# mLSTM head changes on eight cores: normaliser column stored as rows, next head's weights in four pieces, last group's transposes behind the z projection

**Profile.** The page is one execution under the profiler, slowest core; times in us unless marked ns, Lnnn a source line. Parts: engine busy times, 40 slices in busy tenths (PEclk is TensorE's granted clock), DMA queues, the critical chain, the costliest instruction groups (busy, mean ns, idle before and its releaser), DMA issues.

```text
span 972.3 us, 21122 instructions; the slowest of 8 cores (954.1 to 972.3 us)
## 1 busy us (share of the span) xinstructions
PE 821.9 (85%) x6598; PEld 493.3 (51%) x6698; DVE 610.8 (63%) x1294; ACT 516.1 (53%) x1008; POOL 255.5 (26%) x395
## 2 busy tenths in 40 slices
PE   1277999979899998888996799879987799799996
PEld 1234666555555656554654455545554456444442
DVE  4276667776666767755676567655775376666654
ACT  2268748586968769455554255525553355322221
POOL 2161020304131331425333213331343233301000
PEclk9989899999999999899999899979998899999998
DMA  9996323425284354523345423532353656847742
GB/s 166 215 237 117 59 47 89 104 75 135 90 169 92 89 105 108 155 70 118 106 103 139 68 87 99 131 100 69 106 116 91 112 135 152 196 152 97 228 153 107
DMA packets 80088, 116.40 MB, mean 120 GB/s; under 512 B 6458, under 2 KB 64350, under 8 KB 77936
## 3 DMA queue, kind: packets, MB, share of 16 engines
q1 hardware_dynamic: 69600, 88.29, 31.5%
q0 software_dynamic: 9232, 26.24, 17.1%
q10 hardware_dynamic: 1152, 0.52, 0.2%
HBM read 105.46 MB, written 35.81 MB: 145 GB/s over the span
## 4 chain that ended last, share of the span: by engine, by line
PE 59%; issue 12%; DVE 12%; ACT 7%; DMA 4%; POOL 3%; another core or an unknown queue 1%; DVEq 0%; SPq 0%; ACTq 0%; POOLq 0%
DMA arena<-xp 4%; PE bD L2236 3%; PE bA L2236 3%; PE bC L546 3%; PE bC L2236 3%; PE bB L2236 3%; PE bD L1510 3%; PE bA L546 3%; PE bD L546 2%; PE bA L1510 2%; PE bB L1510 2%; PE bB L546 2%; PE bC L1510 2%; DVE mixT L921 2%; PE bC L1546 2%
## 5 line engine op out<-in xcount | busy, mean ns | idle before, releaser
L1941 DVE SCALAR_TENSOR_TENSOR arena<-arena,gbc,bUT 128x514 f32<-128x514 f32 x60 | 44.9, 749 | 58.3 <-PE bUT L1603 58.1
L1953 DVE SCALAR_TENSOR_TENSOR arena<-arena,gbc,bUT 128x512 f32<-128x512 f32 x64 | 47.6, 743 | 48.9 <-PE bUT L1625 48.8
L492 POOL TENSOR_TENSOR arena<-arena 64x1024 bf16<-64x1024 bf16 x8 | 15.1, 1887 | 188.1 <-DVE arena L1025 188.1
L1805 ACT ACTIVATE arena<-arena 128x256 bf16<-128x256 f32 x64 | 26.7, 417 | 68.8 <-DVE arena L1946 68.1
L1466 POOL TENSOR_TENSOR mixT<-arena 128x512 bf16<-128x512 f32 (+1 forms) x40 | 38.9, 993 | 53.2 <-DVE arena L2157 53.0
L997 DVE SCALAR_TENSOR_TENSOR arena<-arena,bUT 128x128 f32<-128x128 f32 x120 | 41.6, 347 | 17.8 <-PE bUT L596 7.3
L1496 POOL TENSOR_TENSOR arena<-arena 128x4 f32<-128x4 f32 (+1 forms) x20 | 18.8, 942 | 128.3 <-DVE arena L2007 128.3
L1436 POOL CAST arena<-arena 128x512 bf16<-128x512 f32 x64 | 39.9, 623 | 43.1 <-DMA arena<-sC 42.9
L810 ACT ACTIVATE arena<-arena 128x128 bf16<-128x128 f32 x128 | 44.5, 395 | 10.6 <-DVE arena L997 7.7
L546 PE MATMUL bA<-hT,wbuf 128*128 128x512 bf16 (+1 forms) x193 | 42.8, 359 | 8.1 <-DVE hT L220 3.5
L546 PE MATMUL bC<-hT,wbuf 128*128 128x512 bf16 (+1 forms) x209 | 44.9, 351 | 5.0 <-DVE hT L220 2.4
(11 more groups left out here) (496 smaller groups left out, 2178.2 us busy)
## 6 DMA issues: line engine op xcount, KB each, us to landing
arena<-sC SPq DMA_DIRECT2D x64, 256.0 KB, 2.8
oCs<-arena SPq DMA_DIRECT2D x64, 256.0 KB, 3.1
mixT<-rsd SPq DMA_DIRECT2D x8, 1056.0 KB, 7.9
wbuf<-xp SPq DMA_DIRECT2D x16, 512.0 KB, 5.1
wbuf<-w_h POOLq DMA_DIRECT2D x12, 512.0 KB, 7.8
ohs<-arena SPq DMA_DIRECT2D x6, 1024.0 KB, 5.1
arena<-xp SPq DMA_DIRECT2D x10, 512.0 KB, 12.2
hT<-w_out POOLq DMA_DIRECT2D x8, 512.0 KB, 9.1
```

What stands on the lines that cost most here:

```text
L1941: e.scalar_tensor_tensor(out=Cst, in0=Cst, scalar=gbc[:, 4 * (j - 1) + i, hm:hm + 1], in1=U, op0=ALU.mult, op1=ALU.add)._wait_ge(s["mU_p"] ...
L1953: e.scalar_tensor_tensor(out=Cin[r % 3], in0=Cin[r % 3], scalar=gbc[:, 16 + b, hm:hm + 1], in1=bUT.rearrange("p (a b) -> p a b", a=2)[:, : ...
```

**Old kernel.**

| | us |
|---|---|
| median of 3 runs | 969.21 (968.75 to 971.53) |
| the profiled execution's own time | 973.89 |
| its span on the slowest core | 972.3 |
| spans of the 8 cores | 954.1 to 972.3 |
| TensorE matmuls busy | 821.9 (85%) |
| VectorE busy | 610.8 (63%) |
| ScalarE busy | 516.1 (53%) |
| GpSimd busy | 255.5 (26%) |

**Task.**

```python
h = _rms(x, norm_g) * (1 + scale[:, None]) + shift[:, None]
proj = jnp.dot(h, w_in) + b_in
hq, hf, hi, hz, mu, mz, mo, mi, mf = jnp.split(proj, SPLIT_IDX, axis=-1)
...
ext = jnp.concatenate([buf, mu], axis=1)
new_buf = ext[:, -(CONV_WIDTH - 1):]          # stored: ocs (samples), ocp (prompt)
xc = silu(conv(ext, conv_w) + conv_b)
q, k, v = blockdiag(xc, wq), blockdiag(xc, wk) * DH ** -0.5, blockdiag(mu, wv)
# per chunk of the mLSTM recurrence:
num = inter * (q @ C) + s @ v
den = inter * (q @ n) + sum(s)
h = num / max(|den|, exp(-m))
C_new = dec * C + k^T v                       # stored: oCp, oCs
n_new = dec * n + sum_j(wC_j k_j)             # stored: onp, ons
h_m = sigmoid(mo) * h
y_m = (_head_rms(h_m, mnorm_g) + skip * xc) * silu(mz)
...
out = x + gate[:, None] * jnp.dot(concat(y_h, y_m), w_out)
```

**Patch.**

- The prompt's normaliser n is no longer stored from the column Cst[:, :, 256] (256 elements of 4 bytes). VectorE copies the column beside the samples' normalisers, one transpose on TensorE turns 34 rows instead of 32, and two rows of 128 are stored, one head later.
- The conv rows of the samples are stored by 3 issues per head instead of 16, with strides over the tokens.
- The weights of the next head (mu and z parts, each in two halves) are loaded in four pieces over the groups of the head before. They go to the other half of wbuf and to unused columns of mixT rows 14 and 15.
- At a unit after a sample unit's front, the transposes of the last group (T) stand behind the first z projection instead of ahead of it, and the first t1 of VectorE with them.

```diff
-            early = bk and n % 5 == 0
+            early = False
             t_use = [("T", p, 0) for p in outs(it)]
             m_bank_use += t_use[:1] * early + [("mz", f, 0)] * (fr and f > 1) + (t_use[1:] if early else t_use) + [("mu", f + 1, 1)] * two
...
+        def w_place(hm, part):
+            return {(0, 0): (0, 0), (0, 1): (0, 1), (1, 0): (1, 0), (1, 1): (1, 1), (2, 0): (0, 0), (2, 1): (0, 1), (3, 0): (1, 0), (3, 1): (0, 0)}[(hm, part)]
+
+        def w_of(hm, part, k, kc):
+            hi, i = w_place(hm, part)
+            if hi:
+                c0 = k % 4 * 256 + kc * 128
+                return whi[i][:, k // 4, c0:c0 + 128]
+            return wlo[:, i, k, kc * 128:(kc + 1) * 128]
...
+        def pool_m_w(e, hm, part, half):
+            hi, i = w_place(hm, part)
+            lo = 2048 * part + 1024 * half
+            out = whi[i][:, half, :] if hi else wbuf[:, 2048 * i + 1024 * half:2048 * i + 1024 * half + 1024]
+            e.dma_start(out=out, in_=w_mz[hm][:, lo:lo + 1024]).then_inc(s["ld_wz" if part else "ld_wu"], 16)
+
+        def pool_m_w_early(e, f):
+            hm, j = f // 5, f % 5
+            if hm == 0:
+                if j == 2:
+                    e.wait_ge(s["qvh_p"], 80)
+                    pool_m_w(e, 1, 0, 0)
+                if j == 3:
+                    pool_m_w(e, 1, 0, 1)
+                    pool_m_w(e, 1, 1, 0)
+                if j == 4:
+                    pool_m_w(e, 1, 1, 1)
+            if hm == 1:
+                if j == 1:
+                    e.wait_ge(s["mz_p"], 10)
+                if j:
+                    pool_m_w(e, 2, (j - 1) // 2, (j - 1) % 2)
+            if hm == 2:
+                if j == 1:
+                    e.wait_ge(s["mz_p"], 20)
+                if j in (1, 2):
+                    pool_m_w(e, 3, 0, j - 1)
+                if j == 4:
+                    e.wait_ge(s["mu_p"], 2 * f + 2)
+                    pool_m_w(e, 3, 1, 0)
+                    pool_m_w(e, 3, 1, 1)
...
                 e.wait_ge(s["mut_v"], 2 * hm + 1)
-                for b in range(16):
-                    e.dma_start(out=ocs[b, :, hm * 256:(hm + 1) * 256], in_=mutok[b * 4 + 1:b * 4 + 4, :]).then_inc(s["st_oc"], 16)
+                for t in range(3):
+                    e.dma_start(out=ocs[:, t, hm * 256:(hm + 1) * 256], in_=mutok[t + 1:64:4, :]).then_inc(s["st_oc"], 16)
                 e.wait_ge(s["ns_v"], 4 * hm + 4)
                 for kc in range(2):
-                    e.dma_start(out=ons[:, hm, kc * 128:(kc + 1) * 128], in_=nout[kc * 16:(kc + 1) * 16, :]).then_inc(s["st_ons"], 16)
+                    e.dma_start(out=ons[:, hm, kc * 128:(kc + 1) * 128], in_=nout[kc * 17:kc * 17 + 16, :]).then_inc(s["st_ons"], 16)
+                if hm:
+                    sp_m_onp(e, hm - 1)
...
-                e.dma_start(out=onp[hm].rearrange("(kc p) -> p kc", p=128), in_=Cst[:, :, 256], allow_slow_non_contiguous=True).then_inc(s["st_oC"], 16)
+
+        def sp_m_onp(e, hm):
+            e.dma_start(out=onp[hm].rearrange("(kc p) -> kc p", kc=2), in_=nout[16:34:17, :]).then_inc(s["st_ons"], 16)
...
+                if front:
+                    pool_m_w_early(e, f)
                 if chunks:
                     pool_m_round(e, n, 2)
                 if front and j == 4 and hm < 3:
-                    e.wait_ge(s["mz_p"], 2 * f + 2)
-                    e.dma_start(out=wbuf[:, 0:4096], in_=w_mz[hm + 1]).then_inc(s["ld_wm"], 16)
...
                     if sample:
-                        e.wait_ge(s["ld_wm"], 16 * (hm + 2))
+                        e.wait_ge(s["ld_wu"], 32 * (hm + 1))
...
-                early = back and not chunks
-                if early and outs(it):
-                    pe_m_T(e, outs(it)[0])
+                early = False
+                if front and sample:
+                    e.wait_ge(s["ld_wz"], 32 * (hm + 1))
                 if front and it > 1:
                     pe_m_wide(e, "mz", f, 0, 1).then_inc(s["mz_p"])
...
+        def pe_m_ncol(e):
+            e.transpose(out=bO[0:34, 128:256], in_=ncol.rearrange("p kc b -> p (kc b)"), identity=ident32).then_inc(s["ns_p"])
...
+        def dve_m_nlast(e, bh):
+            e.wait_ge(s["C_v"], 16 * bh)
+            e.wait_ge(s["ns_p"], 3 * bh)
+            return e.tensor_copy(out=ncol[:, :, 16], in_=Cst[:, :, 256])
```

More of the change, by code:

```diff
@@ L684, in pe_h @@
                         if h == 7:
-                            e.wait_ge(s["ld_wm"], 32)
+                            e.wait_ge(s["ld_wu"], 32)
                             pe_m_wide(e, "mu", 0, 0, 0).then_inc(s["mu_p"])
@@ L702, in pe_h @@
                     if n == 38:
+                        e.wait_ge(s["ld_wz"], 32)
                         pe_m_wide(e, "mz", 0, 0, 1).then_inc(s["mz_p"])
@@ L1191, in dve_gt @@
                 e.tensor_copy(out=gtok[:, half * 512:(half + 1) * 512], in_=h_bank_of("gt", half)[0:17, :])._wait_ge(s["gt_p"], half + 1).then_inc(s["gt_v"])
-        sems("ld_wm ld_wmo ld_buf ld_n ld_C0 ld_C1 ld_C2 st_C0 st_C1 st_C2 st_oC st_ons st_oc")
+        sems("ld_wu ld_wz ld_wmo ld_buf ld_n ld_C0 ld_C1 ld_C2 st_C0 st_C1 st_C2 st_oC st_ons st_oc")
         sems("bufT_p bufT_v pz_g rm_v one_g kz_g")
@@ L1212, in build_nc @@
         Z2 = pair((2, 188))
-        nout = AR.alloc(32, (128,), F32); nob = AR.alloc(128, (2, 16), BF16); gnold = AR.alloc(128, (2, 16), F32); ncol = AR.alloc(128, (2, 16), F32)
+        nout = AR.alloc(34, (128,), F32); nob = AR.alloc(128, (2, 16), BF16); gnold = AR.alloc(128, (2, 16), F32); ncol = AR.alloc(128, (2, 17), F32)
         Cgq2 = pair((2, 257)); Cgb2 = pair((2, 257))
@@ L1264, in build_nc @@
         bufrow = shaped(mixT[0:48, 8:10, :].rearrange("p a b -> p (a b)")[:, 0:2048].bitcast(F32), 1024, (1024,), F32)
-        wmz = wbuf[:, 0:4096].rearrange("p (k s c) -> p k s c", k=8, s=2)
+        wlo = wbuf[:, 0:4096].rearrange("p (s k c) -> p s k c", s=2, k=8)
+        whi = [mixT[:, 14:16, 1024:2048], mixT[:, 14:16, 0:1024]]
         wmo = wbuf[:, 4096:6144].rearrange("p (k c) -> p k c", k=8)
@@ L1363, in pool_m_wz @@
             e.wait_ge(s["gate_p"], 70 + 10 * part)
-            e.dma_start(out=wbuf[:, 2048 * part:2048 * part + 2048], in_=w_mz[0][:, 2048 * part:2048 * part + 2048]).then_inc(s["ld_wm"], 16)
+            for half in range(2):
+                lo = 2048 * part + 1024 * half
+                e.dma_start(out=wbuf[:, lo:lo + 1024], in_=w_mz[0][:, lo:lo + 1024]).then_inc(s["ld_wz" if part else "ld_wu"], 16)
+        def pool_m_w(e, hm, part, half):
+            hi, i = w_place(hm, part)
+            lo = 2048 * part + 1024 * half
+            out = whi[i][:, half, :] if hi else wbuf[:, 2048 * i + 1024 * half:2048 * i + 1024 * half + 1024]
[25 more added lines that the diff above has]
+                    pool_m_w(e, 3, 1, 1)
         def pool_m_consts(e):
@@ L1378, in pool_m_consts @@
             e.memset(to2[1][:, :, 256:258], 0.0)
+            e.memset(ncol, 0.0)
             e.memset(mhalf, -0.5).then_inc(s["pz_g"])
@@ L1414, in sp_m @@
                 e.dma_start(out=oCp[hm].rearrange("(kc p) v -> p kc v", p=128), in_=Cst[:, :, 0:256]).then_inc(s["st_oC"], 16)
-                e.dma_start(out=onp[hm].rearrange("(kc p) -> p kc", p=128), in_=Cst[:, :, 256], allow_slow_non_contiguous=True).then_inc(s["st_oC"], 16)
+        def sp_m_onp(e, hm):
+            e.dma_start(out=onp[hm].rearrange("(kc p) -> kc p", kc=2), in_=nout[16:34:17, :]).then_inc(s["st_ons"], 16)
         def sp_m_end(e):
-            e.wait_ge(s["st_oc"], 16 * 17 * 4)
-            e.wait_ge(s["st_oC"], 128)
-            e.wait_ge(s["st_ons"], 128)
+            e.wait_ge(s["ns_v"], 18)
+            sp_m_onp(e, 3)
+            e.wait_ge(s["st_oc"], 16 * 4 * 4)
+            e.wait_ge(s["st_oC"], 64)
+            e.wait_ge(s["st_ons"], 192)
             for c in range(3):
@@ L1509, in pe_m_wide @@
             for k in range(8):
-                ins = e.matmul(bank[:, 0:T], lhsT=wmz[:, k, part, kc * 128:(kc + 1) * 128], rhs=hT[:, k, tok0:tok0 + T], start=(k == 0), stop=(k == 7))
+                ins = e.matmul(bank[:, 0:T], lhsT=w_of(hm, part, k, kc), rhs=hT[:, k, tok0:tok0 + T], start=(k == 0), stop=(k == 7))
             return ins
@@ L1674, in pe_m @@
                     pe_o_tile(e, 4)
+                    e.wait_ge(s["ns_v"], 17)
+                    e.wait_ge(s["ho_v"], 64)
+                    pe_m_ncol(e)
                 if chunks:
                     pe_m_chunk(e, n, 0)
-                early = back and not chunks
-                if early and outs(it):
-                    pe_m_T(e, outs(it)[0])
+                early = False
+                if front and sample:
+                    e.wait_ge(s["ld_wz"], 32 * (hm + 1))
                 if front and it > 1:
@@ L1699, in pe_m @@
                     e.wait_ge(s["ns_v"], 4 * bh + 3)
-                    e.transpose(out=bO[0:32, 128:256], in_=ncol.rearrange("p kc b -> p (kc b)"), identity=ident32).then_inc(s["ns_p"])
+                    pe_m_ncol(e)
```

(30 more changed lines are left out.)

**After the run.**

| | before | after |
|---|---|---|
| median, us | 970.37 (968.75 to 973.36, 4 runs) | 960.02 (959.07 to 961.44, 4 runs) |
| spans of the cores in the profiled execution | 954.1 to 972.3 | 951.7 to 958.0 |
| TensorE matmuls busy, slowest core | 821.9 | 823.8 |

A forecast was written before the change was run, and what follows sets the result against it. TensorE was taken to set the pace through the mLSTM part, its head-change waits ended by loads and small VectorE steps; terms of 5.0, 4, 3, 2 and 3 us made 17, less 7 for other cores: 960 us, range 952 to 968.

The forecast's parts named there:

- The weights: At a head change, TensorE's 3.3 and 1.7 us waits for the next head's weights vanish with piecewise loads: 5.0 us.
- The casts of the C state: TensorE's 12.2 us of waits for these casts shrink with four stores for seventeen and weights spread: 4 us gone.
- The transposes: The z projection put ahead fills TensorE's 2.2 us wait for normalised rows: 1 us at each of three head changes, 3 us.
- The remote stop: ScalarE's 3.98 us standstill behind the 4-byte column store and conv stores; if they cause it, half is freed: 2 us.
- The clock: Granted clock averaged 0.86 in the stretch at a head change; fewer stops give about 1 us a change, 3 us.
- The other cores: Other cores, ending down to 954.1 us, lack some waits, so another becomes slowest: 7 us left for that.
- The last store at the end: The last normaliser store at the kernel's end, together with extra issues on GpSimd, costs well under 1 us.

**Why the prediction was right in its time and wrong in two of its terms.**

**The main cause.** The kernel before lost its time mainly to two separate, irregular delays, which hit some cores and spared others, and the time is that of the slowest of eight. One was TensorE's wait for the next head's weights, 3.5 to 5.8 us on four of the eight cores. The other was a stop of ScalarE and VectorE, 3 to 6 us long, on three of the eight, which appeared only in kernels that store the normaliser column as 256 elements of 4 bytes. Taking away one leaves the other to set the end. By the estimated ratios, the time fell by 0.25% with the normaliser stored as rows alone (965.52 against 969.15 us), by 0.19% with the early weights alone, which is within the noise (967.43 against 969.15), and by 1.27% with both together (956.03 against 967.33). The mean core gained 3.2 us by either and 5.9 us by both; the slowest core stayed 7 to 8 us behind the mean with either alone, as before, and 2.7 us with both. The whole change gave 1.18%. The two delays are not all: before, one core had neither and still ended at 965.5 us. TensorE waited 20.2 us there for casts of the C state, 8.4 of them at once, for a state load that SyncE issued 2.2 us behind two loads of the output projection's weights.

**Time and direction.** 960 us (952 to 968) was forecast and 960.02 measured. The total is better than some of its terms: what was too much in one made up for what was too little in another.

**The weights (forecast 5.0 us).** Loading the next head's weights in pieces over the head before was to take away TensorE's wait for them. The step was right: the wait, 5.8 us on the slowest core before, is on no core after. What the forecast did not see is that this pays for the chip only together with the rows: alone it gave 0.19%, with an interval from 0.5% faster to 0.1% slower.

**The casts of the C state (forecast 4 us).** The size was right, 12.2 us of waits became 6.8 on that core, but half of the reason was wrong. The forecast blamed the weights' load, but also SyncE's sixteen conv stores with their 11.76 us of issue. Storing the conv rows by three issues alone changed nothing (968.49 against 969.15 us). Over the eight cores TensorE's wait for the casts fell from 15.4 us on average to 8.7 with the early weights alone and to 11.7 with the rows alone, but only to 13.6 with the fewer conv stores alone. The longest waits point the same way: of the 14 of 2 us or more before, eleven end 11 to 23 us behind the issue of the 1 MB load of weights, the other three follow loads of the output projection's weights, and none lies within 26 us behind the conv stores. With the early weights alone three such waits are left. So it was mainly the weights in one load that delayed the state loads. Why these waits also became shorter with the rows alone is not shown. The weights and the state loads did not share a queue, as the forecast had it: GpSimd issues the one and SyncE the other, and the profile lists them as separate queues.

**The transposes (forecast 3 us).** This step failed. The transposes had waited 2.2 us for normalised rows at a head change, and the forecast filled that with the z projection and counted 1 us a head change as won. It even named the next obstacle, the normaliser product that needs a later VectorE result, but took it as a partial one. In the trace after, that product waits 2.0 us at each head change: the wait moved from one product to the next behind the same chain of VectorE, so nothing is won. Moving the transposes alone made the kernel slightly slower, 971.47 against 969.15 us (ratio 1.0022, 1.0002 to 1.0042). The whole change without this part took 955.31 us at a ratio of 0.9867, against 0.9882 with it; that difference is within the noise.

**The remote stop (forecast 2 us, half of a 3.98 us stop of ScalarE whose releaser the profile calls remote).** This was under-sized. The suspicion of the 4-byte store was right: with the rows alone no core has such a wait, and the packets of 1 KB and more that took over 3 us, 26 to 42 a core before, become 0 or 1. It deserved a full term and more. The core that was slowest before had two such stops, and the forecast counted half of the first. TensorE stood idle 2.8 us behind the first and 4.4 us behind the second (the profile puts the first down to no engine):

```profile
553.69 0.58 PE L1533 MATMUL bA<-bc_hi,wbd_s 128*128 128x512 bf16 x1 [2.84 <-issue]
```

```profile
768.88 1.13 DVE L2045 SCALAR_TENSOR_TENSOR arena<-bA,ectok,cmask_s 128x128 bf16<-128x128 f32 x4 [5.78 <-remote]
...
770.47 0.37 PE L1591 MATMUL bO<-arena 128*128 128x257 bf16 x1 [4.35 <-DVE arena L2045]
```

In the kernel with early weights, the core with the longest single stop (5.6 us in VectorE, 5.3 in ScalarE) ended at 967.8 us, while the cores without one ended at 948.6 to 955.2; part of that distance is casts, for which this core also waited longest (13.3 us). In the four kernels that have the column store, each of the 33 waits of this kind over 1 us ended 9 to 17 us behind such a store of its core. The link from the store to the stop is shown by taking the store away: none is left on any core in the four kernels that store rows. How it works inside is not: the profile does not name the releaser, and that the engines waited for their instructions is only a guess. The Trainium skill says, in Runtime: NRT & Kernel Launch, section Instruction fetch mechanics, that engines fetch their program in blocks of 16 KiB through a DMA queue of their own. The trace agrees, with 61 packets of 16,384 B in the instruction queue before and after; from 430 us on their longest took 3.1 to 7.6 us by core before and 1.3 to 3.3 after. But in the kernel with the early weights alone one core stopped for 5.5 us while none of its instruction packets took over 1.9 us from 430 us on, so these packets alone do not explain the stop.

**The clock (forecast 3 us).** Fewer stops were to keep TensorE's granted clock up. The direction was right: in the head change's 25 us the clock rose from 0.86 to 0.93 of full speed, and over that core's whole span from 0.960 to 0.976. No run separates its share in us. With the rows alone, the four cores that still waited 4.1 to 5.3 us for weights ended at 962.2 us on average and the other four at 953.1, 9.0 us apart. Their waits for weights (4.9 against 1.0 us on average) and for casts (13.0 against 10.4) account for 6.5 us of it. The rest goes with mean clocks of 0.968 and 0.976, so an idle stretch probably costs more than itself; that the clock took all of the rest is not shown.

**The other cores (7 us taken off the sum).** In the two profiled executions the core that was slowest before gained 18.7 us (972.3 to 953.6), close to the sum of 17. But that execution of the kernel before took 973.89 us, more than any of the four that were timed (968.75 to 973.36), so its slowest core had an unlucky share of the delays. That another core would then end last, core 1 at 958.0, and that the chip would gain some 10 us, was the step that made the total right. The 7 us was a guess from the span of the quickest core, and it came out partly by luck: the forecast took the delays as one core's list to be added up, where each is a lottery over eight cores.

**The last store at the end** was forecast at well under 1 us, and nothing contradicts it: the normaliser store is issued at 950.71 us, 0.6 us behind that of the last result at 950.09, in a span of 953.6.

**What to carry to other kernels.**

When the metric is the slowest of several cores, list the waits of every core, not of the slowest alone. A delay that hits half of the cores by chance hides another one of the same size, and two repairs that each show 0.2% alone can be worth over 1% together; judge them together before dropping one. Work moved into a wait wins nothing if the next instruction waits for the same engine's chain: find the last link of that chain first.

**What the runs showed of the hardware.**

- A store of 256 elements of 4 bytes, four times in the kernel, lengthened others' transfers: in the 20 us after its last issue on one core, 30 of 500 packets of 4096 B took 3.2 to 7.7 us, against a median of 0.16, while its own packets were short. The Trainium skill's page DMA: Bandwidth & Descriptors, section Why small descriptors are slow (HBM only), puts a fixed overhead on each packet. The trace agrees: a packet of 4 B took 0.014 us on average, about a tenth of that median for a thousandth of the bytes. The harm here lay in the packets of others.
- ScalarE, VectorE and SyncE came back from a stop within 0.3 us of each other, at 552.85, 552.95 and 552.68 us on the core that was slowest before. SyncE's sixteen conv issues ahead of it took 11.76 us. Ahead of the core's other stop they took 5.53 us, and with three issues in their place stops of 3.8 and 2.1 us remained: the long issue is not the cause of the stop.
